# Raw rows in the expert gather, the gain applied at the turn, and two token-row products at the router

### What does this kernel compute?

```python
def second_block(x, p, ...):
    ...
    x = x + jnp.einsum('bse,ed->bsd', mix, w_out[i])
    x = x + moe(rmsnorm_2(x, g_ffn[i]), w_router[i], b_router[i], w_gate_up[i],
                b_gate_up[i], w_down[i], b_down[i])
    gate = jax.nn.sigmoid(jnp.einsum('bsd,de->bse', rmsnorm_2(x, g_ple[i]), w_ple_gate[i]))
    x = x + jnp.einsum('bsp,pd->bsd', p[i], w_ple_proj[i]) * gate
    return rmsnorm_2(x, g_final)

def moe(h, ...):
    logits = (hf @ w_router + b_router).astype(jnp.float32)
    topv, topi = lax.top_k(logits, TOP_K)
    gates = jax.nn.softmax(topv, axis=-1)
    ...
        gu = xb @ w_gate_up[e] + b_gate_up[e]
        g, u = gu[:, :D_EXPERT], gu[:, D_EXPERT:]
        g = jnp.minimum(g, SWIGLU_LIMIT)
        u = jnp.clip(u, -SWIGLU_LIMIT, SWIGLU_LIMIT)
        glu = g * jax.nn.sigmoid(SWIGLU_ALPHA * g)
        return ((u + 1.0) * glu) @ w_down[e] + b_down[e]
```

### What was edited?

The normed rows `h2` are no longer made. The gather takes the raw rows of `x`, its one-hot matrix `P1` holds the token's `rstd` where it held 1, and the gain of the norm is applied in the last copy into `XT`, which moves from ScalarE to VectorE; the gain is loaded as 8 numbers for each partition (`gX`) where it was a broadcast of 0.5 MB. One of ScalarE's two squares runs before the copies of the turned `x`. VectorE counts equal logits with a scan instead of five doubling steps. The first expert's bias rows come after its second tile. The token rows of p are loaded and turned during the output projection, half of `w_ple_proj`'s products (the second 128 tokens) are made between logits and ranks and kept in SBUF (`ple_late`), and those two products are gone from the end. This is the diff, with one line of context:

```diff
--- before.py
+++ after.py
@@ -61,7 +61,7 @@
 MIX_BANKS = (2, 3, 5, 6)
-PLE_BANKS = (0, 1, 3, 2)
+PLE_BANKS = (0, 1)
 PLE_UNITS = ((0, 0, 0, 512), (0, 1, 0, 512), (1, 0, 0, 512), (1, 1, 0, 256), (1, 1, 256, 256))
@@ -134,8 +134,8 @@
         ONCE = {
-            "pe_once": ("vec_ps", "taps_ps", "gain_ps", "pool_ps", "pmix_ps", "logits_ps", "rank_ps", "count_ps", "pT_ps", "gatesT_ps"),
-            "act_once": ("vec_sb", "taps_sb", "gain_sb", "lam_exp", "sincos", "pooled", "pmixed", "gate_exp", "pT_sb", "gatesT"),
+            "pe_once": ("vec_ps", "taps_ps", "gain_ps", "pool_ps", "pmix_ps", "pT_ps", "logits_ps", "rank_ps", "count_ps", "gatesT_ps"),
+            "act_once": ("vec_sb", "taps_sb", "gain_sb", "lam_exp", "sincos", "pooled", "pmixed", "pT_sb", "gate_exp", "ple_sb", "gatesT"),
             "dve_once": ("ones_set", "mix_gain", "lam_sums", "angles", "top_neg", "mask_sb", "gates_sb"),
@@ -331,7 +331,7 @@
 
-        h2 = view(0, 2048).rearrange("p (t c) -> p t c", t=NT)
+        x_sq = view(0, 2048).rearrange("p (t c) -> p t c", t=NT)
         ptok = view(2048, 512).rearrange("p (t c) -> p t c", t=NT)
@@ -356,8 +356,11 @@
         brow = view(7808, 32)
+        gX_rows = view(7840, KC)
+        gX = gX_rows.rearrange("p (h c) -> p c h", h=2)
         biases = view(9600, 1024)
-        grow = view(6144, 1024)
+        wp_early = view(4608, 2048).rearrange("p (k n) -> p k n", k=2)
+        ple_late = [view(10624, NB), view(2048, NB)]
         pl = [view(3072 + n * NB, NB) for n in range(4)]
@@ -518,9 +521,13 @@
             load(brow, a["b_router_2"].broadcast_to([P, NE]), "ffn_in")
-            load(grow, a["g_ffn_2"].broadcast_to([P, D]), "g_ffn_in")
+            sp.dma_start(gX_rows.rearrange("p (j k) -> p j k", k=2), a["g_ffn_2"][0].rearrange("(j p k) -> p j k", p=P, k=2),
+                         allow_slow_non_contiguous=True).then_inc(s("ffn_in"), 16)
+            sp.wait_ge(s("at_qkT_ps"), DEPTH * H + PAIRS)
+            load(ptok, a["p_2"][0, 0].rearrange("(t p) c -> p t c", p=P), "ple_in")
+            sp.wait_ge(s("at_y"), DEPTH * H + PAIRS)
+            load(wp_early, a["w_ple_proj_2"][0].rearrange(lay, p=P), "wp_in")
             sp.wait_ge(s("x_mixed"), 4)
-            load(ptok, a["p_2"][0, 0].rearrange("(t p) c -> p t c", p=P), "ple_in")
             load(biases[0:NE, :], a["b_down_2"][0], "bias_in")
@@ -1065,6 +1072,11 @@
             mix_out(1, range(4, 7))
+            pe.wait_ge(s("ple_in"), 16)
+            for t in range(NT):
+                for k in range(2):
+                    mm = pe.transpose(pb[7][:, k * S + t * P:k * S + (t + 1) * P], ptok[:, t, k * P:(k + 1) * P], ident)
+            mm.then_inc(once("pT_ps"), 1)
             mix_out(2, range(4, 7))
@@ -1072,10 +1084,14 @@
             transpose16(blk(x), 7, ("x_mixed", 2, 2))
-            pe.wait_ge(s("ffn_in"), 16 * 2)
+            pe.wait_ge(s("ffn_in"), 16 * 3)
             for t in range(NT):
...
             mm.then_inc(once("logits_ps"), 1)
+            await_once(pe, "pT_sb")
+            pe.wait_ge(s("wp_in"), 16)
+            for g in range(2):
+                product(pb[5 + g][:, :], lambda k: pT[:, k, P:2 * P], lambda k: wp_early[:, k, g * NB:(g + 1) * NB], 2).then_inc(s("ple_ps"), 1)
 
@@ -1088,7 +1104,7 @@
                     for hf in range(2):
-                        mm = pe.matmul(pb[3][hf * 64:(hf + 1) * 64, :], P1[:, t, :], h2[:, t, hf * NB:(hf + 1) * NB],
+                        mm = pe.matmul(pb[3][hf * 64:(hf + 1) * 64, :], P1[:, t, :], x[:, t, hf * NB:(hf + 1) * NB],
                                        start=(t == 0), stop=(t == 1))
@@ -1109,7 +1125,7 @@
                 await_once(pe, "gates_sb")
-                await_once(pe, "pT_sb")
+                await_once(pe, "ple_sb")
                 pe.wait_ge(s("rounds_known"), 1)
@@ -1133,19 +1149,26 @@
                 pe.wait_ge(s("chosen"), i + 1)
-                for hf in range(2):
-                    for g in range(2):
-                        rows_of = slice(NE * (g + 1), NE * (g + 2))
-                        pe.matmul(pb[g][hf * 64:(hf + 1) * 64, :], chosen[rows_of, :], biases[rows_of, hf * NB:(hf + 1) * NB],
-                                  start=True, stop=False)
+
+                def bias_rows():
+                    for hf in range(2):
+                        for g in range(2):
+                            rows_of = slice(NE * (g + 1), NE * (g + 2))
+                            pe.matmul(pb[g][hf * 64:(hf + 1) * 64, :], chosen[rows_of, :], biases[rows_of, hf * NB:(hf + 1) * NB],
+                                      start=not first, stop=False)
+
+                if not first:
+                    bias_rows()
                 for j in range(4):
+                    if first and j == 2:
+                        bias_rows()
                     wj = weights(j).rearrange("p (k n) -> p k n", k=2)
...
                                 mm = pe.matmul(pb[g][hf * 64:(hf + 1) * 64, :], XT[:, 2 * (j % 2) + kk, j // 2, :], wj[:, kk, c:c + NB],
-                                               start=False, stop=(j == 3 and kk == 1))
+                                               start=(first and j == 0 and kk == 0), stop=(j == 3 and kk == 1))
                     mm.then_inc(s("tile_used"), 1)
@@ -1175,15 +1198,9 @@
             pe.wait_ge(s("onehot"), 1)
-            pe.wait_ge(s("h2_sb"), NT)
             gather()
...
             turn_gathered()
-            pe.wait_ge(s("ple_in"), 16)
-            for t in range(NT):
-                for k in range(2):
-                    mm = pe.transpose(pb[2][:, k * S + t * P:k * S + (t + 1) * P], ptok[:, t, k * P:(k + 1) * P], ident)
-            mm.then_inc(once("pT_ps"), 1)
             for q in range(GROUP):
@@ -1210,9 +1227,8 @@
             ple_rows(1)
-            ple_rows(2)
             pe.wait_ge(s("x_moe"), 4)
-            transpose16(blk(x), 8, None, 4, lambda: ple_rows(3))
+            transpose16(blk(x), 8, None, 4)
             for u, (t, g, c, n) in enumerate(PLE_UNITS):
@@ -1556,10 +1572,19 @@
             pair_oT(2)
+            await_once(act, "pT_ps")
+            act.activation(pT, pb[7][:, :].rearrange("p (k t) -> p k t", k=2), ACT.Copy).then_inc(once("pT_sb"), 1)
             pair_oT(3)
 
+            def mixed_square(t):
+                act.wait_ge(s("x_mixed"), 2 * (t + 1))
+                me.do(act.activation(x_sq[:, t, :], x[:, t, :], ACT.Square, accum_out=ss[:, t:t + 1]))
+
+            mixed_square(0)
             copies16(7, lambda k: (hT[:, k, :], vec[:, V_FFN + k:V_FFN + k + 1]))
-            row_rstd(me, h2, "x_mixed")
+            mixed_square(1)
+            me.fence()
+            ss_rstd(me)
             await_once(act, "top_neg")
@@ -1568,15 +1593,12 @@
 
-            def turned(n):
-                act.wait_ge(s("XT_ps"), n)
-                act.activation(XT, pb[3][:, :].rearrange("p (c h t) -> p c h t", c=4, h=2), ACT.Copy).then_inc(s("XT_sb"), 1)
-
             act.preload_act_table_set("sigmoid_and_others")
+            act.wait_ge(s("ple_ps"), 2)
+            for g in range(2):
+                last = act.activation(ple_late[g], pb[5 + g][:, :], ACT.Copy)
+            last.then_inc(once("ple_sb"), 1)
             gathered(1)
-            turned(1)
-            await_once(act, "pT_ps")
-            act.activation(pT, pb[2][:, :].rearrange("p (k t) -> p k t", k=2), ACT.Copy).then_inc(once("pT_sb"), 1)
 
@@ -1590,7 +1612,6 @@
             act.activation(gatesT[0:NE, :], pb[2][0:NE, 0:2 * P], ACT.Copy).then_inc(once("gatesT"), 1)
-            turned(2)
             results(0)
@@ -1598,7 +1619,6 @@
                 gathered(i + 2)
-                turned(i + 2)
                 results(i)
@@ -2164,11 +2184,9 @@
             dve.wait_ge(s("x_mixed"), 4)
-            dve.wait_ge(s("g_ffn_in"), 16)
             copies16(7, lambda k: (hT[:, k, :], vec[:, V_FFN + k:V_FFN + k + 1]))
             dve.memset(CT, 0.0)
-            normed(h2, DEPTH + 2, grow, "h2_sb")
-            dve.wait_ge(s("ffn_in"), 16 * 2)
+            dve.wait_ge(s("ffn_in"), 16 * 3)
             r2 = Steps(dve, "dve_router_steps")
@@ -2186,13 +2204,11 @@
             r2.link(dve.tensor_scalar(rt[:, 4:6], rt[:, 2:4], -1.0, float(TOPK), ALU.mult, ALU.add))
-            src, dst = m_eq, pre0
-            for sh in (1, 2, 4, 8, 16):
-                r2.do(dve.tensor_copy(dst[:, :, 0:sh], src[:, :, 0:sh]))
-                r2.link(dve.tensor_tensor(dst[:, :, sh:NE], src[:, :, sh:NE], src[:, :, 0:NE - sh], ALU.add))
-                src, dst = dst, (pre1 if dst is pre0 else pre0)
             for t in range(NT):
-                r2.do(dve.scalar_tensor_tensor(msk[:, t, :], src[:, t, :], rt[:, 4 + t:5 + t], m_eq[:, t, :], ALU.is_le, ALU.mult))
+                r2.do(dve.tensor_tensor_scan(pre0[:, t, :], ones[:, 0:NE], m_eq[:, t, :], 0.0, ALU.mult, ALU.add))
+            r2.fence()
+            for t in range(NT):
```

(16 more changed lines are left out.)

### What did one profiled run look like?

One profiled execution on the slowest core, in us unless ns is written; L12 is line 12 of the kernel. 1 busy time (PEld: TensorE's weight loads), 2 busy tenths in 40 slices (PEclk: granted clock), 3 DMA queues, 4 the chain that ended last, 5 costly groups with the idle time before them and its releaser, 6 DMA issues.

```text
span 2074.8 us, 25981 instructions
## 1 busy us (share of the span) xinstructions
PE 1989.0 (96%) x10322; PEld 1067.2 (51%) x10322; DVE 722.5 (35%) x2031; ACT 448.8 (22%) x1114; POOL 100.9 (5%) x84
## 2 busy tenths in 40 slices
PE   8999999999999999999997999999999999999998
PEld 7754667885864566885463333333333333333334
DVE  4668665212768566212143111111111111101112
ACT  2161555211052455211121000000000000000003
POOL 0031220000022121000000000000000000000000
PEclk9999999999999999999998999999999999999999
DMA  7633212343543311346719999999999999999992
GB/s 244 258 122 122 82 42 82 122 162 122 204 163 123 121 42 43 122 161 223 263 54 367 429 428 427 428 429 429 427 429 429 429 428 428 428 430 429 427 425 104
DMA packets 102998, 551.28 MB, mean 266 GB/s; under 512 B 8926, under 2 KB 13442, under 8 KB 77827
## 3 DMA queue, kind: packets, MB, share of 16 engines
q1 hardware_dynamic: 102914, 550.13, 65.9%
HBM read 546.90 MB, written 3.21 MB: 265 GB/s over the span
## 4 chain that ended last, share of the span: by engine, by line
PE 78%; DMA 17%; DVE 2%; ACT 1%; issue 1%; SPq 0%; DVEq 0%; ACTq 0%
PE bank L582 28%; PE bank L1147 13%; DMA ring<-w_gate_up_dram 8%; DMA region<-w_gate_up_dram 8%; PE bank L1173 8%; PE bank L705 6%; PE bank L945 3%; PE bank L930 3%; PE bank L1105 2%; PE bank L1091 2%; PE bank L1029 1%; PE bank L1139 1%; DMA ring<-w_in_dram 1%; PE bank L789 1%; PE bank L846 1%
## 5 line engine op out<-in xcount | busy, mean ns | idle before, releaser
L1147 PE MATMUL bank<-ring,region 128*64 128x512 f32 x1280 | 286.4, 596 | 16.2 <-DMA ring<-w_gate_up_dram 16.2
L582 PE MATMUL bank<-hT,ring 128*128 128x256 f32 x1280 | 284.6, 384 | 4.2 <-DMA ring<-w_in_dram 4.2
L2243 DVE TENSOR_SCALAR region<-bank 128x512 f32<-128x512 f32 x32 | 22.1, 692 | 717.9 <-PE bank L1147 717.9
L582 PEld LDWEIGHTS bank<-hT,ring 128*128 128x128 f32 x1280 | 244.7, 192 | 39.8 <-issue 4.8
L1147 PEld LDWEIGHTS bank<-ring,region 128*64 128x64 f32 x1280 | 87.5, 137 | 212.4 <-issue 174.2
L582 PE MATMUL bank<-ring,hT 128*128 128x512 f32 (+1 forms) x464 | 194.8, 577 | 0.0
L1147 PE MATMUL bank<-region 128*64 128x512 f32 x768 | 172.2, 595 | 13.5 <-DMA region<-w_gate_up_dram 13.5
L1173 PE MATMUL bank<-ring,region 128*64 128x512 f32 x640 | 142.6, 595 | 10.5 <-DVE region L2253 6.9
L582 PEld LDWEIGHTS bank<-ring,hT 128*128 128x128 f32 x464 | 87.5, 190 | 99.9 <-issue 98.5
L1583 ACT ACTIVATE region<-region 128x512 f32<-128x512 f32 x32 | 20.2, 630 | 519.9 <-DVE region L2243 519.9
L705 PE MATMUL bank<-ring,hT 128*128 128x512 f32 x256 | 129.2, 607 | 0.0
(11 more groups left out here) (356 smaller groups left out, 2178.4 us busy)
## 6 DMA issues: line engine op xcount, KB each, us to landing
ring<-w_gate_up_dram SPq DMA_DIRECT2D x80, 2048.0 KB, 31.0
region<-w_gate_up_dram SPq DMA_DIRECT2D x48, 2048.0 KB, 32.3
ring<-w_in_dram SPq DMA_DIRECT2D x44, 2048.0 KB, 7.9
ring<-w_down_dram SPq DMA_DIRECT2D x40, 2048.0 KB, 35.2
region<-w_down_dram SPq DMA_DIRECT2D x24, 2048.0 KB, 35.3
ring<-w_out_dram SPq DMA_DIRECT2D x5, 2048.0 KB, 8.0
ring<-rows_scratch SPq DMA_DIRECT2D x4, 2048.0 KB, 9.4
ring<-w_pa_dram SPq DMA_DIRECT2D x4, 2048.0 KB, 7.9
```

What stands on the lines that cost most here:

```text
L582: mm = pe.matmul(dst, lhs(k), w(k), start=(k == 0), stop=(k == n_k - 1))
L1147: mm = pe.matmul(pb[g][hf * 64:(hf + 1) * 64, :], XT[:, 2 * (j % 2) + kk, j // 2, :], wj[:, kk, c:c + NB], start=False, stop=(j == 3 and k ...
L2243: dve.tensor_scalar(gm, pb[0][:, :], 7.0, None, ALU.min).then_inc(s("g_clamped"), 1)
```

### What were the times without the change?

| | |
|---|---|
| three runs | 2083.38, 2082.91, 2077.3 us |
| median | 2082.91 us |
| profiled execution | 2076.57 us |
| its span | 2074.8 us |
| mean granted TensorE clock | 0.995 |
| PE busy | 1989.0 us (96%) |
| VectorE (DVE) busy | 722.5 us (35%) |
| ScalarE (ACT) busy | 448.8 us (22%) |
| chain that ended last | PE 78%, DMA 17%, DVE 2% |
| HBM read | 546.90 MB |

### Faster or slower?

The edit hardly moved the run time (-0.36%).

| | before | after |
|---|---|---|
| median of the timed executions | 2077.81 us (10) | 2072.53 us (10) |
| lowest and highest | 2076.74 to 2083.38 us | 2071.42 to 2074.8 us |
| ratio, 95% interval | | 0.9964, 0.9953 to 0.9975 |
| profiled execution, its span | 2076.57 us, 2074.8 us | 2074.05 us, 2071.9 us |
| a second trace: execution, span | 2077.22 us, 2075.4 us | 2072.56 us, 2070.5 us |

The kernel is faster by 5.3 us in the medians. The ratio says 0.36% (about 7.5 us) because executions of the kernel before lie at two levels, 2076.7 to 2078.3 us and 2082.9 to 2083.4 us, three of ten at the upper one, and none of the kernel after does; the three times known ahead of the prediction were two of the upper level and one of the lower. The seven executions at the lower level have their median at 2077.36 us, 4.8 us above the kernel after.

The account below looks back on a forecast made before the run. From about 1450 us on the weight stream was taken to bound the kernel. Terms of -4.8, -0.6, -1.0 and +0.45 us summed to about -6.0 us, and 2076.5 us was predicted, range 2071 to 2082.

Parts of the forecast that it names:

- base: The time of the kernel before from which the forecast took its 6.0 us: 2082.91 us, the median of three executions.
- largest term: Opening of the mixture of experts: an earlier first expert closes two idle stretches of the weight queue, 4.8 us.
- Both gaps close: Opening of the mixture of experts: two idle stretches of the weight queue, 2.4 us each, vanish with an earlier first expert.
- The first expert 6 us earlier: Router: less VectorE work and a faster gather start the first expert about 6 us earlier, its first tile's release another 1.1.
- TensorE should stay at its full clock: Router: with two products between logits and ranks, the gather takes about 1.8 us and not 3.7.
- The two token-row products: Moved from the end to between logits and ranks: about 3.5 us there, hardly delaying ranks; about 1.0 us gained at the end.
- The small terms: Load of p 0.6 us gained, end about 1.0 us gained, four turns of p 0.45 us lost, turn in the loop free.
- The load of p out of the way of the stream: Ahead of the weight stream: the token rows of p, 0.25 MB, leave that place, giving 0.6 us of the queue.
- the end at 1.0: End of the kernel: one product pair of 3.63 us halved and a later one gone, about 1.0 us of gain.
- the turns of p: Output projection: four turns of p cost 0.45 us.
- The turn that moved to VectorE in the loop: Loop: it has 7 us before it is needed and costs nothing.
- The way to a slower kernel: Queue as long as before whatever its gaps; turns of p, load waits and strided multiply on the path: 2085 us, chance 0.03.

### Why was the prediction right in direction, and wrong in its base and in the size of its largest term?

The main cause of the measured 5.3 us (2077.81 to 2072.53 us) is that the weight queue stands idle less in the opening of the mixture of experts. From there on the kernel is bound by that queue, which moves 428 GB/s, so each idle microsecond is paid at the end. The idle time fell from 5.0 and 5.5 us in two traces to 1.9 us in two traces, and the stream of expert weights from 919.8 and 920.2 us to 917.0 and 916.65 us. With VectorE's router made as long as before, and all else as changed, the idle was 5.4 us, the stream 920.0 us and the kernel took 2076.93 us. The end behind the last weight tile gives another 1.3 us, and the token rows that no longer load ahead of the stream 0.56 us; four turns of p cost 0.44 us. These parts make 4.5 us. Between the executions at the kernel's lower level (median 2077.36 us) and the kernel after lie 4.8 us; the rest of the 5.3 us comes of the upper level, which three of the ten executions before reached.

The Trainium skill's page "DMA: Bandwidth & Descriptors", in "Where 436 GB/s comes from", puts the ceiling of the 16 ports at 435 GB/s; the 428 GB/s of the trace lie just under it.

- **The base: the first step that failed.** The forecast took its 6.0 us from the median of three executions, 2082.91 us. Ten of them have their median at 2077.81 us; two of the three had come from an upper level. This is the largest error: 2076.5 us is only 1.3 us under the later median, and 5.3 us were measured. The forecast lies 4.0 us above the measured time, of which the base is 5.1 us; a gain forecast 0.7 us too large and a result stated 0.4 us under its own sum (2082.91 - 5.95 = 2076.96 us) took some of that back. The range of 2071 to 2082 us holds 2072.53 us, 1.5 us from its lower end.
- **"Both gaps close", 4.8 us: the second step that failed.** The first idle stretch closed, of the second 1.9 us were left, and the stream is 3.2 us shorter. The forecast had both end with the release of the first expert's first tile; the second ends with the release of its first down tile. With the four down-bias products moved behind the first down tiles no idle was left, the stream took 915.65 us and the kernel 2070.19 us. The claim that closing the gaps is paid out at the end was right. (Its reading that the queue moved 415 to 441 GB/s in every slice but these two leaves out the first two slices of the stream, 264 and 400 GB/s; nothing hangs on it.)
- **The first expert 6 us earlier.** Right: it starts 11.6 us behind the first weight issue and not 17.6, and its first tile is released 7.0 us earlier. But its first down tile, which ends the second idle stretch, begins only 3.6 us earlier (37.0 against 40.6 us). Of the 7.0 us, 1.25 go back because the bias rows that were moved behind the second tile still stand ahead of the down tiles, and about 2.6 to a low clock there; 0.35 us of waiting fell away.
- **"TensorE should stay at its full clock".** Right for the gather, 1.94 us against 3.68, and wrong behind it: the forecast stopped looking at the gather. From 1124 to about 1131 us the granted clock was 0.50, the down-bias products took 5.27 us against 3.69, and with the turns and the first down tiles behind them (5.27 - 3.69) + (0.62 - 0.37) + 2 x (0.85 - 0.48) + (7.66 - 7.09) = 3.1 us were given back, 2.6 of them ahead of the first down tile. That is more than the 1.9 us of idle time that stayed in the second gap. The router shows what idle time does: with TensorE idle for 7.7 us the granted clock there was 0.50 before, and with the two products in that time it was 1.00 after. The Trainium skill's page "TensorE: Matmul & The Clock Gate", in its Part 1 on the clock gate, says that "the default state is throttled, and activity releases the throttle"; the router's 0.50 and 1.00 agree. For the later low spell the runs don't settle the cause. Short products in three waits between 1101 and 1123 us brought the clock to 1.00 throughout, and so did moving the down-bias products with the waits left as they were, in one trace each; and a second trace of the kernel before had a low spell there that the first had not. The short products cost about as much as they gave: 2073.49 us.
- **The two token-row products.** They were priced by what they take from the end, and by the gather. With them back at the end the kernel took 2076.38 us. In its one trace the end took only 0.9 us more, but the stream 5.1 us more, since at 1.2 GHz the gather took 3.71 us, the first 32 matrix products of the first expert 9.83 us against 7.09, and the down biases 5.16 us. That trace, of 2077.37 us, is of the slower half of its ten executions (granted clock 0.991 and below); the faster half has its median at 2074.41 us, so the early products are worth about 2 us there and more in the slower half. Against the kernel before in the same sitting (2078.97 us) the shorter router without the early products gains 2.6 us, and the early products with the long router 2.0 us.
- **The small terms.** The load of p out of the way of the stream was forecast at 0.6 us of the queue's time; 0.56 us were measured, but as an earlier first issue, of which SyncE's issue of that load is 0.4 us, so the number came out for another reason; the end at 1.0 and is 1.3, with VectorE's four additions (2.49 us) and the copies (1.57 us) now bare in the chain; the turns of p at 0.45 and are 0.44 us. The turn that moved to VectorE in the loop stands in no chain behind the first expert.
- **The way to a slower kernel**, that the queue is as long as before whatever its idle time, is refuted: length minus idle stayed at 915 us within 0.6 us in seven of eight traces, and is 916.5 us in the eighth, with the short products, for a reason that isn't known.

Not settled: why executions of the kernel before reach about 2083 us in 3 of 10, 8 of 20 and 7 of 13 cases. They have a lower mean granted clock (0.99 against 0.994), but none was traced. The one traced execution with such a clock, of the kernel with the two products back at the end, lost it in the opening, for about 17 and 7 us.

### What carries over to other kernels?

Where a stream of weights sets the end, look for the slices in which its queue is idle before it becomes the bound; what releases the slot that ends each of them is the path that counts, and the last such slot bounds the gain. Follow an earlier start up to that slot, with TensorE's granted clock at every step, since a spell of half clock that is gone in one place may come back behind it. Work that is of use anyway, put into a long idle time of TensorE, can be worth more than what it saves where it stood (about 2 us or more here, against 0.9 us at the end); useless work put into short waits was worth nothing here. And take the base from more than three executions when the spread is as large as the effect.

### What was not expected of the hardware?

The granted clock fell at 1124 us, some 20 us behind the idle stretch that the change removed, with TensorE busy all of 1110 to 1120 us and 3.4 of the 4 us after that. In one trace each it didn't fall when three waits of under 1 us were filled, nor with the waits left and the down-bias products elsewhere. As the second trace of the kernel before had a low spell near there and the first had none, the cause stays open. With the router slow again TensorE was idle from 1098.6 to 1101.9 us and its clock still 1.00 up to 1103.9 us: there the low clock came behind the idle time, and the cost with it. In the kernel before, idle from 1093.0 us, it came inside it, from 1094.0 us. And one low spell at 1.2 GHz made a 7.09 us group of products 9.83 us long, without any wait inside it.
